# Expert outputs summed by accumulating indirect DMA into a table in device memory, in place of one-hot matmuls

### What does this kernel compute?

```python
def expert_choice_ffn(n, w_router, w_gate, w_up, w_down):
    Bsz, L, D = n.shape
    cap = EC_FACTOR * L // N_EXPERTS
    logits = jnp.einsum('bld,de->ble', n, w_router).astype(F32)
    aff = jax.nn.softmax(logits, axis=-1)
    vals, idx = lax.top_k(jnp.swapaxes(aff, 1, 2), cap)
    xs = jax.vmap(lambda hb, ib: hb[ib])(n, idx)
    a = jnp.einsum('becd,edf->becf', xs, w_gate)
    u = jnp.einsum('becd,edf->becf', xs, w_up)
    y = jnp.einsum('becf,efd->becd', jax.nn.silu(a) * u, w_down) * vals[..., None].astype(n.dtype)
    return jax.vmap(lambda yb, ib: jnp.zeros((L, D), yb.dtype).at[ib.reshape(-1)].add(yb.reshape(-1, D)))(y, idx)
```

### What was edited?

A table `choice_sum` of 2 x 512 rows in device memory is cleared at the end of the stage before. For pairs 0 to 6, GpSimd adds the 128 rows of `ye` to the table with an accumulating indirect DMA; the first expert of a pair goes to the upper 512 rows, the second to the lower ones, since two experts of a pair may choose the same token (`lifted` holds the row numbers). ScalarE waits for the scatter of pair j-1 before it writes `ye` of pair j. Once the seventh scatter has landed, SyncE reads the whole table (4.19 MB) into slot 0 of the weight ring, VectorE adds both halves to `hid` (`fold`), and the last pair is spread by TensorE and added as before.

```diff
                 sp.dma_start(A["moe_rows"].rearrange("(n p) d -> p n d", p=P),
                              nothing.unsqueeze(1).to_broadcast([P, (UNITS + 2) * UT // P, D])).then_inc(cleared, 16)
+                sp.dma_start(A["choice_sum"].rearrange("(n p) d -> p n d", p=P),
+                             nothing.unsqueeze(1).to_broadcast([P, 2 * TILES, D])).then_inc(cleared, 16)
...
+    def scatter(self, pool, j, rows, summed):
+
+        pool.indirect_dma_start(out=self.table, out_offset=bass.IndirectOffsetOnAxis(ap=self.lifted[:, j:j + 1], axis=0),
+                                in_=rows, in_offset=None, compute_op=ALU.add).then_inc(summed, 16)
...
+                do(dve.tensor_scalar(choice.lifted[:, :], choice.token[:, :], route.lift, None, ALU.add))
...
+        table = weights.ring[:, 0, :, :].rearrange("p a (t c) -> p a t c", t=TILES)
+        FINAL = PAIRS - 1
...
                     weights.load(sp, n)
+                sp.wait_ge(used, 3 * FINAL)
+                sp.wait_ge(summed, 16 * FINAL)
+                sp.dma_start(table, choice.table.rearrange("(a t p) c -> p a t c", a=2, p=P)).then_inc(table_in, 16)
 
             @block.gpsimd
             def _(pool):
-                for j in range(2, PAIRS):
-                    pool.wait_ge(turned, 2 * (j - 2) + 2)
-                    choice.gather(pool, j)
+                for j in range(FINAL):
+                    if j + 2 < PAIRS:
+                        pool.wait_ge(turned, 2 * j + 2)
+                        choice.gather(pool, j + 2)
+                    pool.wait_ge(y_out, 2 * j + 2)
+                    if j:
+                        pool.wait_ge(summed, 16 * j)
+                    choice.scatter(pool, j, ye[:, :], summed)
...
                     if j + 1 < PAIRS:
                         turn_rows(j + 1, 1)
-                    if j:
-                        spread(j - 1, 0)
                     pe.wait_ge(h_made, j + 1)
                     for f in range(FB):
                         last = pe.transpose(pt[:, f * P:(f + 1) * P], hid_e[:, f * P:(f + 1) * P], ident)
                     last.then_inc(t_made, 1)
-                    if j:
-                        spread(j - 1, 1)
                     contract(j)
                 for half in range(2):
-                    spread(PAIRS - 1, half)
+                    spread(half)
...
                         if j:
-                            act.wait_ge(o_made, (2 * j - 1 + half) * TILES)
+                            act.wait_ge(summed, 16 * j)
...
+                def fold():
+                    dve.wait_ge(table_in, 16)
+                    for a in range(2):
+                        for t in range(TILES):
+                            if a:
+                                dve.wait_ge(folded, t + 1)
+                            dve.tensor_tensor(core.hid[:, t, :], core.hid[:, t, :], table[:, a, t, :], ALU.add).then_inc(folded, 1)
...
+                dve.tensor_scalar(sc[:, :], route.tokens, choice.token[:, FINAL:PAIRS], None, ALU.is_equal).then_inc(sc_made, 1)
                 for j in range(PAIRS):
-                    pick(j)
                     dve.wait_ge(silu, j + 1)
                     dve.wait_ge(up_made, j + 1)
                     if j:
                         dve.wait_ge(t_made, j)
                     dve.tensor_tensor(hid_e[:, :], act_g[:, :], pu[:, :], ALU.mult).then_inc(h_made, 1)
-                    if j:
-                        add(j - 1)
-                add(PAIRS - 1)
+                fold()
+                add()
```

More of the change, by code:

```diff
@@ L1294, in _ @@
                              nothing.unsqueeze(1).to_broadcast([P, (UNITS + 2) * UT // P, D])).then_inc(cleared, 16)
+                sp.dma_start(A["choice_sum"].rearrange("(n p) d -> p n d", p=P),
+                             nothing.unsqueeze(1).to_broadcast([P, 2 * TILES, D])).then_inc(cleared, 16)
                 sp.dma_start(A["moe_out"].rearrange("(n p) d -> p n d", p=P),
                              nothing.unsqueeze(1).to_broadcast([P, UNITS * UT // P, D])).then_inc(cleared, 16)
-                sp.wait_ge(cleared, 32)
+                sp.wait_ge(cleared, 48)
             @block.gpsimd
@@ L1732 @@
 class RouteConstants:
-    WIDTH = CAP + TILES + PAIRS * NE + SEQ
+    WIDTH = CAP + TILES + PAIRS * NE + SEQ + 1
     def __init__(self, core, ctx):
@@ L1742, in __init__ @@
         self.own = self.shapes[:, at:at + PAIRS * NE].rearrange("p (j e) -> p j e", e=NE)
-        self.tokens = self.shapes[:, at + PAIRS * NE:]
+        self.tokens = self.shapes[:, at + PAIRS * NE:self.WIDTH - 1]
+        self.lift = self.shapes[:, self.WIDTH - 1:]
     def load(self, sp, A):
@@ L1757, in __init__ @@
         self.index = ctx.enter_context(core.nc.sbuf_tensor("slot_token", [P, PAIRS], mybir.dt.uint32))
+        self.table = A["choice_sum"]
+        self.lifted = ctx.enter_context(core.nc.sbuf_tensor("slot_row", [P, PAIRS], mybir.dt.uint32))
         self.token = core.sb(ctx, "slot_token_f", [P, PAIRS])
@@ L1894, in expert_choice_ffn @@
         xe = sb("xe", 2, DK, P)
-        sc = sb("sc", 2, SEQ)
+        sc = sb("sc", SEQ)
         act_g = sb("act_g", FF)
@@ L1901, in expert_choice_ffn @@
         py, po = (core.ps(ctx, s, [P, 2, BANK]) for s in ("py", "po"))
-        names = "used turned x_out gate_made up_made silu h_made t_made t_out y_made y_out sc_made o_made o_read"
-        used, turned, x_out, gate_made, up_made, silu, h_made, t_made, t_out, y_made, y_out, sc_made, o_made, o_read = (
-            core.sem(s) for s in names.split())
+        names = "used turned x_out gate_made up_made silu h_made t_made t_out y_made y_out sc_made o_made o_read table_in folded"
+        (used, turned, x_out, gate_made, up_made, silu, h_made, t_made, t_out, y_made, y_out, sc_made, o_made, o_read, table_in,
+         folded) = (core.sem(s) for s in names.split())
+        summed = core.lasting_sem("rows_summed")
+        table = weights.ring[:, 0, :, :].rearrange("p a (t c) -> p a t c", t=TILES)
+        FINAL = PAIRS - 1
         ident = core.cst[:, ID0:ID0 + P]
@@ L1942, in expand, with spread @@
                     pe.sem_inc(used, 1)
-                def spread(j, half):
-                    pe.wait_ge(sc_made, j + 1)
-                    pe.wait_ge(y_out, 2 * j + half + 1)
+                def spread(half):
+                    pe.wait_ge(sc_made, 1)
+                    pe.wait_ge(y_out, 2 * FINAL + half + 1)
                     for t in range(TILES):
-                        n = (2 * j + half) * TILES + t
+                        n = half * TILES + t
                         if n >= 2:
                             pe.wait_ge(o_read, n - 1)
-                        pe.matmul(po[:, n % 2, :], sc[:, j % 2, t * P:(t + 1) * P], ye[:, half * BANK:(half + 1) * BANK],
+                        pe.matmul(po[:, n % 2, :], sc[:, t * P:(t + 1) * P], ye[:, half * BANK:(half + 1) * BANK],
                                   start=True, stop=True).then_inc(o_made, 1)
@@ L2026, in _, with add @@
             def _(dve):
[L2027 to L2032, removed]
+                def fold():
[5 more added lines that the diff above has]
+                            dve.tensor_tensor(core.hid[:, t, :], core.hid[:, t, :], table[:, a, t, :], ALU.add).then_inc(folded, 1)
+                def add():
                     for half in range(2):
                         for t in range(TILES):
-                            n = (2 * j + half) * TILES + t
+                            n = half * TILES + t
+                            dve.wait_ge(folded, TILES + t + 1)
                             dve.wait_ge(o_made, n + 1)
@@ L2091, in route_constants @@
     return np.concatenate([np.tile(np.arange(CAP), (P, 1)), r[:, None] + P * np.arange(TILES), own.reshape(P, -1),
-                           np.tile(np.arange(SEQ), (P, 1))], axis=1)
+                           np.tile(np.arange(SEQ), (P, 1)), r[:, None] // CAP * SEQ], axis=1)
 META, NTOK = 16, SEQ + 16
@@ L3603 @@
     A["choice_rows"] = nc.dram_tensor("choice_rows", (SEQ, D), F32, kind="Internal").ap()
+    A["choice_sum"] = nc.dram_tensor("choice_sum", (2 * SEQ, D), F32, kind="Internal").ap()
     A["scratch"] = nc.dram_tensor("bias_lines", (QH, P, NDIST), F32, kind="Internal").ap()
```

### What does the profiler show before the change?

The page is one execution under the profiler, slowest core; times in us unless marked ns, Lnnn a source line. Parts: engine busy times, 40 slices in busy tenths (PEclk is TensorE's granted clock), DMA queues, the critical chain, the costliest instruction groups (busy, mean ns, idle before and its releaser), DMA issues. The chain is left out here.

```text
span 3206.7 us, 43786 instructions
## 1 busy us (share of the span) xinstructions
PE 2981.5 (93%) x18418; PEld 1840.9 (57%) x18418; DVE 1047.9 (33%) x1946; ACT 549.4 (17%) x1262; POOL 220.6 (7%) x204
## 2 busy tenths in 40 slices
PE   8998899998779979989999999999999799999897
PEld 5544788654343338867578884478776444444343
DVE  5666665653311233731400002109222311111014
ACT  3222333221111121133000000011240000000001
POOL 0001321340000000011000000000010100000000
PEclk9998899999879979999999999999999799999998
DMA  3411000116289931202012142011220614547917
GB/s 115 107 53 44 4 17 26 43 40 248 120 338 431 426 111 47 105 27 118 0 53 78 66 162 86 0 55 72 78 94 1 271 50 203 232 171 320 414 49 290
DMA packets 79478, 414.04 MB, mean 129 GB/s; under 512 B 10675, under 2 KB 16179, under 8 KB 63588
## 3 DMA queue, kind: packets, MB, share of 16 engines
q1 hardware_dynamic: 68028, 384.75, 30.3%
q10 hardware_dynamic: 7848, 14.61, 1.9%
q0 software_dynamic: 3456, 12.58, 1.0%
HBM read 383.17 MB, written 28.76 MB: 128 GB/s over the span
## 5 line engine op out<-in xcount | busy, mean ns | idle before, releaser
L3318 PE MATMUL pgu<-gu,xg 128*64 128x320 f32 (+1 forms) x2560 | 393.4, 462 | 8.9 <-POOLq L3246 8.9
L2893 PE MATMUL pp<-feat,lead 128*128 128x264 f32 x1408 | 315.8, 388 | 2.0 <-DVEq L2907 2.0
L3318 PEld LDWEIGHTS pgu<-gu,xg 128*64 128x64 f32 x2560 | 182.3, 137 | 204.7 <-issue 130.3
L2893 PEld LDWEIGHTS pp<-feat,lead 128*128 128x128 f32 x1408 | 269.0, 191 | 48.7 <-DVEq L2907 2.3
L312 PE MATMUL proj<-feat,w 128*128 128x512 f32 x576 | 254.4, 595 | 2.6 <-PEq L153 2.6
L2465 PE MATMUL ring<-feat,lead 128*128 128x264 f32 x1024 | 243.3, 397 | 3.0 <-PEq L2253 1.5
L2465 PEld LDWEIGHTS ring<-feat,lead 128*128 128x128 f32 x1024 | 198.1, 196 | 40.4 <-issue 6.2
L3325 PE MATMUL py<-down,hm_t 128*64 128x512 f32 x880 | 200.3, 603 | 10.0 <-POOLq L3246 10.0
L2465 PE MATMUL ring<-feat,w 128*128 128x264 f32 x896 | 209.4, 390 | 0.0
L2465 PEld LDWEIGHTS ring<-feat,w 128*128 128x128 f32 x896 | 169.1, 192 | 30.3 <-issue 2.4
L312 PEld LDWEIGHTS proj<-feat,w 128*128 128x128 f32 x576 | 106.7, 190 | 123.8 <-issue 123.8
(11 more groups left out here) (493 smaller groups left out, 3479.2 us busy)
## 6 DMA issues: line engine op xcount, KB each, us to landing
gu<-in_moe_gu SPq DMA_DIRECT2D x16, 3072.0 KB, 13.4
gu<-in_moe_gu SPq DMA_DIRECT2D x16, 2560.0 KB, 15.8
ring<-in_w_gate SPq DMA_DIRECT2D x16, 2048.0 KB, 13.6
ring<-in_w_up SPq DMA_DIRECT2D x16, 2048.0 KB, 15.5
ring<-in_w_down SPq DMA_DIRECT2D x16, 2048.0 KB, 17.7
w<-in_w_in SPq DMA_DIRECT2D x15, 2048.0 KB, 7.7
down<-in_moe_down SPq DMA_DIRECT2D x8, 3072.0 KB
lead<-in_ffn_up SPq DMA_DIRECT2D x22, 1024.0 KB, 4.8
```

The source lines that it names most:

```text
L2893: last = pe.matmul(pp[:, b, a, half, 0:HALF], w[:, b, a, k * P:(k + 1) * P], core.feat[:, k, half * HALF:(half + 1) * HALF], start=k == 0, ...
L3318: last = pe.matmul(pgu[half(h), part, 0:n], xg[:, k, :], w[:, k, h, :], start=k == 0, stop=k == DK - 1)
```

### How fast was the old version?

| what | us |
|---|---|
| median of 3 runs | 3216.73 |
| lowest and highest run | 3210.89, 3224.13 |
| span of the profiled execution (a further run; only its span is given) | 3206.7 |
| TensorE busy, whole span | 2981.5 (93%) |
| VectorE busy, whole span | 1047.9 (33%) |
| first and last spread matmul start at | 955.9, 1163.2 |
| one record of a spread matmul (median of 128; two records for each matmul) | 0.592 |
| gather of one pair's rows, issue to landing (median of 8) | 10.8 |

### What did the forecast say?

Weight transfers were taken to bound the first block's experts once TensorE is faster: last weights near 1127, plus 19 us of scatters, table, folds and adds, ending near 1174 against 1164.6, about 10 us more. Predicted 3226 us, range 3210 to 3246.

### Did it help?

New time over old: 1.0024, so close to no change.

| | median us | lowest, highest | runs |
|---|---|---|---|
| before | 3214.69 | 3210.89, 3224.13 | 17 |
| after | 3222.21 | 3218.64, 3229.31 | 17 |

The ratio after to before is 1.0024, 95% interval 1.0016 to 1.0033: the changed kernel is 7.5 us slower (5 to 11 by the interval). The profiled execution of after has a span of 3227.3 us and took 3229.31 us, the longest of the 17, so its span is not set against the one of before. I measure inside the traces instead, from the first issue of the stage's weights to the end of the last add to `hid`, because everything that the change touches but the clearing lies between those two points.

What follows compares the result with a forecast made beforehand.

Steps and rivals of the forecast that it cites:

- Only a part of TensorE's freed time was worth something: First block's experts, 904 to 1165 us: some 53 us of TensorE's work goes, but the last weights still land near 1127.
- The price of a scatter, put at two gathers' time on the DMA engines: Seven accumulating scatters of 0.52 MB in the first block's experts: each twice a gather's 1.3 us, 19 us in all.
- The table comes last and delays the end: Behind the last weights near 1146: 4.19 MB table, 9.7 us, to 1156; eight folds to near 1167; last adds near 1174.
- The same 16 engines serve both queues: Scatters load the same engines as the experts' weights: 19 us added, so the last weights land near 1146, not 1127.
- The clearing costs nothing: Clearing the table falls into a stretch that doesn't set the end, so it adds no time.
- The forecast's clear loss: Accumulating rows at a quarter of the gathers' rate, 5.3 us each: 3245 us; slower by over 0.5% had chance 0.34.

### Why was the prediction right?

The forecast was 3226 us in a range of 3210 to 3246 us, most likely within 0.5%. Measured were 3222.2 us, against 3214.7 before. The main cause: the experts' stage is bound by the transfer of its weights as soon as TensorE gets faster, and the change pays for its freed TensorE time with work for those same DMA engines. Take the stage's length in the traces, from the issue of its first weight load to the end of its last add. Removing the spreads brought 21.4 us; put back alone, the seven accumulating scatters took 18.7 us and the table with its folding 12.9 us; both together took 30.0 us, so that the stage is 8.6 us longer than before (310.8 against 302.15 us).

**Only a part of TensorE's freed time was worth something: held.** The step was that 53 us of spread matmuls go, but that the last weights can't land before about 1127 us, since the DMA engines had no gap before. With the spreads removed and nothing added, the last contraction waited for its weights until 1127.3 us on the clock of the trace before, and the stage got 21.4 us shorter instead of some 53. Before, the last contraction started at 1148.68 us, so TensorE ran 21.4 us behind the transfers, which had filled the ring ahead of it; that lag was the whole gain to be had.

**The price of a scatter, put at two gathers' time on the DMA engines: held.** The estimate was 2.7 us each, 19 us for seven. With the scatters put back alone the stage grew by 18.7 us, and their queue's time by 17.9 us, 2.6 us each. The factor of two fits the plain write better than the gather: a gather takes 1.5 us of the engines in this stage (4.2% of 281 us for eight, in the kernel with the spreads removed and nothing added), a little more than the 1.3 us read from the whole span. With the accumulate taken away, so that the same bytes were written plainly, the stage was 9.2 us shorter than in the changed kernel: half of the price is the addition. The Trainium skill, page "Collectives: The Full Stack", section "The bandwidth ceiling: the fold count and why AG ≠ RS ≠ AR", says for collectives that a reducing transfer is about half as fast because the add needs two source reads, not because the adding takes time; the halving agrees with this case (seven scatters took 17.9 us of the queue's time, seven plain ones 8.7 us), while no run here separates the second read from the adding itself.

**The table comes last and delays the end: held, with two terms off.** Foreseen were 9.7 us of transfer, eight folds of 1.22 us, and adds of 0.9 us each. The folds took 9.17 us for eight, 1.15 each. The last eight adds took 9.6 us (1169.18 to 1178.79) and not 7.2: TensorE stood still for 9.3 us, since its two result buffers wait for VectorE, which folds first, and it came back at a lower granted clock (0.71 on average from 1169 to 1179 us; over the last spread of the kernel with nothing added it was 1.00). Together the tail behind the table was 18.7 us, where the forecast had 18 (1156 to 1174). By its own terms the forecast's tail is 17 us and ends at 1173 us, since eight folds from 1156 end at 1166 and not at 1167. On the clock of the trace before, the table was in at 1154.5 us and the last add ended at 1173.2 us. That the end fits so closely is partly luck: errors of one to two microseconds of opposite sign cancel.

**The same 16 engines serve both queues: held.** The gathers and scatters run on another queue than the weights, and the prediction added their times up as if they shared one resource. The sum of the two parts measured alone, 18.7 us for the scatters and 12.9 us for the table, comes within 1.6 us of the 30.0 us that both cost together. The Trainium skill, page "DMA: Bandwidth & Descriptors", section "Issuing engines are not separate DMA queues", states that transfers started by any engine run on the same 16 DMA engines and interleave; this trace agrees: with the scatters the DMA share stays full and the rate is 402 to 416 GB/s in each 40 us from 940 to 1140 us, where before it was 424 to 431 GB/s from 940 to 1100 us.

**The clearing costs nothing: not tried.** The 4.19 MB of zeros are written in the stage before. The first load was issued at 868.0 us in the changed kernel and at 862.4 us before, but 2.9 us of this were there before the clearing was asked for (the last weights of the part before it were asked for at 725.0 and 722.2 us). From there to the first load it took 140.3 us before and 140.2 to 143.0 us in the five kernels that clear the table, each in one trace. A cost of up to 3 us can't be excluded; none shows in the medians, where the whole kernel grew by 7.5 us and the stage alone by 8.6 us. The clearing was never removed alone.

The forecast's clear loss, scatters at a quarter of the gathers' rate or 5.3 us each, didn't come about: a scatter took 2.6 us of the engines. From issue to landing it took 13.2 us (median of seven) among saturated transfers, a plain one 11.3 us.

### What carries over to other kernels?

An engine that is 97% busy beside transfers that are 100% busy hides a second limit close behind the first; what can be gained is read from how long the stage goes on after the last transfer (37 us here), less the work that must follow that transfer (15.9 us), and not from the busy time that is taken away (53 us). Moving work from the busy engine to the DMA engines then costs twice: by the bytes, and for accumulating writes about as much again, here 17.9 us of the engines' time against 8.7 us for plain writes. An experiment that leaves results out may change a loop whose length depends on the data further on, so compare the stage, not the total.

### What had not been expected of the hardware

TensorE lost clock in the short waits for weights. With the spreads present it ran at a granted clock of 1.00 through the whole stretch from 922 to 1127 us; after the change the mean was 0.94, and 0.91 in the 40 us from 1020 us and from 1100 us, which is a mean over its two levels (1.2 and 2.4 GHz). A group of 32 matmul records on one weight piece took 7.09 us after waits for weights of up to 2.18 us, and 8.75 to 9.81 us after the five waits of 4.17 to 4.94 us. The length of the wait alone doesn't decide: in the kernel with nothing added, one group took 8.78 us after a wait of 2.50 us and another 7.09 us after 3.77 us. In the middle of the stage the lower clock shows no cost, since the DMA share stays at 1.01 and the weights are late in any case. At the end it adds about 2.3 us to the last spread, where nothing hides it; this is an estimate, since the spread's last 12 records took 8.07 us and would take 5.8 us at the pace of the kernel with nothing added, whose 16 took 7.74 us. These rows show TensorE's matmuls on gate and up over the stage in the changed kernel (durations in ns, least, median, most):

```profile
L1961 PE MATMUL pg<-ring,xe x256: 592/592/1115, 918.4 to 1134.7; 128*64 128x512 f32 x128
L1961 PE MATMUL pu<-ring,xe x256: 592/593/1116, 928.2 to 1148.4; 128*64 128x512 f32 x128
```

The longest matmul records are almost twice the median, as the lower level would have it.

GpSimd itself also pays for accumulating: one scatter's issue took 1.59 us with the addition (median of seven) and 0.99 us without, with the same rows. It waits for ScalarE most of the time (194.5 us before its seven scatters), so no cost of this shows here.
